# All six chunks normalised into six buffers ahead of the modulation; gate and decay sums between the first head's projections

**Profiler page.** The page is one execution under the profiler, slowest core; times in us unless marked ns, Lnnn a source line. Parts: engine busy times, 40 slices in busy tenths (PEclk is TensorE's granted clock), DMA queues, the critical chain, the costliest instruction groups (busy, mean ns, idle before and its releaser), DMA issues.

```text
span 2227.4 us, 45578 instructions
## 1 busy us (share of the span) xinstructions
PE 1831.2 (82%) x16061; PEld 1007.9 (45%) x16062; DVE 833.5 (37%) x2146; ACT 605.2 (27%) x1177; POOL 485.8 (22%) x749
## 2 busy tenths in 40 slices
PE   3678889888898886857889997889988698998880
PEld 2456757667575664442333432333333243333330
DVE  2446666566665653221223121222222122222226
ACT  3222222322223230112333232332323233233231
POOL 4332614326143250000111110111111011111113
PEclk8789999999999996958999998999999899999995
DMA  9312012020120123319997969979889958979985
GB/s 309 111 59 76 23 53 66 9 75 19 57 66 9 57 76 145 148 64 376 385 407 290 352 250 390 398 279 369 315 317 403 410 216 345 380 285 404 405 325 191
DMA packets 144026, 496.47 MB, mean 223 GB/s; under 512 B 13264, under 2 KB 56345, under 8 KB 111129
## 3 DMA queue, kind: packets, MB, share of 16 engines
q1 hardware_dynamic: 119346, 455.03, 52.9%
q0 software_dynamic: 8256, 27.40, 3.7%
q10 hardware_dynamic: 16391, 13.60, 1.9%
HBM read 481.43 MB, written 22.94 MB: 226 GB/s over the span
## 4 chain that ended last, share of the span: by engine, by line
PE 65%; DMA 12%; DVE 12%; issue 6%; ACT 3%; SPq 1%; POOL 1%; ACTq 0%; DVEq 0%; POOLq 0%
PE psum L1824 17%; PE psum L1848 13%; PE psum L1513 8%; DMA ring<-in_moe_w_gu 5%; DMA a_front<-xs,tok_now 4%; PE psum L1573 3%; PE psum L1566 3%; PE psum L1740 2%; PE psum L1523 2%; PE psum L1781 2%; PE psum L1797 2%; DMA ys<-a_front 2%; PE psum L1581 1%; PE psum L1664 1%; PE psum L1684 1%
## 5 line engine op out<-in xcount | busy, mean ns | idle before, releaser
L1824 PE MATMUL psum<-ring,a_front 128*32 128x512 f32 x5056 | 590.0, 606 | 51.5 <-issue 25.7
L1848 PE MATMUL psum<-ring,a_front 128*32 128x256 f32 x5056 | 327.9, 419 | 12.8 <-POOL a_front L649 10.7
L1824 PEld LDWEIGHTS psum<-ring,a_front 128*32 128x32 f32 x5056 | 154.8, 111 | 383.0 <-issue 339.2
L1513 PE MATMUL psum<-a_front,ring 128*128 128x512 f32 (+1 forms) x640 | 267.7, 532 | 3.3 <-ACT decays L715 2.2
L1848 PEld LDWEIGHTS psum<-ring,a_front 128*32 128x32 f32 x5056 | 177.3, 120 | 148.9 <-issue 68.6
L630 POOL COPY tok_now<-tok_of 32x1 uint32 (+1 forms) x81 | 14.4, 178 | 812.2 <-PE psum L1781 651.2
L585 POOL TENSOR_TENSOR ring<-ring,lvl 128x384 f32<-128x384 f32 x96 | 108.1, 1126 | 315.9 <-DVE ring L1050 315.9
L891 ACT ACT_TABLE_LOAD x79 | 101.4, 1283 | 275.2 <-PE psum L1824 275.0
L1392 DVE TENSOR_TENSOR a_front<-a_front,psum 128x256 f32 x79 | 33.3, 421 | 351.9 <-PE psum L1853 348.7
L1378 DVE TENSOR_TENSOR a_front<-a_front,psum 128x512 f32<-128x512 f32 x79 | 54.3, 687 | 279.4 <-PE psum L1831 279.4
L1513 PEld LDWEIGHTS psum<-a_front,ring 128*128 128x128 f32 x640 | 111.2, 200 | 40.2 <-issue 32.4
(11 more groups left out here) (283 smaller groups left out, 2440.1 us busy)
## 6 DMA issues: line engine op xcount, KB each, us to landing
ring<-in_moe_w_gu SPq DMA_DIRECT2D x128, 2048.0 KB, 17.3
ring<-in_moe_w_down SPq DMA_DIRECT2D x64, 2048.0 KB, 20.3
ring<-in_ada_w SPq DMA_DIRECT2D x12, 2048.0 KB, 10.2
ring<-in_gdn_w_in SPq DMA_DIRECT2D x32, 512.0 KB, 5.3
ys<-a_front ACTq DMA_DIRECT2D x316, 32.0 KB
ys<-in_x POOLq DMA_DIRECT2D x1, 8192.0 KB, 31.8
ring<-in_gdn_w_out SPq DMA_DIRECT2D x1, 4096.0 KB, 13.0
x_sb<-in_x ACTq DMA_DIRECT2D x1, 2048.0 KB, 8.7
```

Source lines behind the costliest of these rows:

```text
L1513: ins = mm(b[:, 0:n_tok], win[:, q, k, :], hT[:, k, lo:lo + n_tok], start=(k == 0), stop=(k == KT - 1))
L1824: ins = mm(bank[q // 2][j * BLK:(j + 1) * BLK, :], xT[:, 2 * q + k, :], w[:, k, :, j * QC:(j + 1) * QC], start=(q % 2 == 0 and k == 0), st ...
L1848: ins = mm(bank[2 + q][j * BLK:(j + 1) * BLK, 0:QC], act_now[:, 4 * q + k, :], w[:, k, j * QC:(j + 1) * QC], start=(k == 0), stop=(q == 0 ...
```

**Old kernel.**

| what | value |
|---|---|
| median of 3 runs | 2225.7 us (2225.53 to 2227.95) |
| profiled execution | 2229.21 us, span 2227.4 us |
| TensorE | busy 1831.2 us (82%) |
| VectorE | busy 833.5 us (37%) |
| ScalarE | busy 605.2 us (27%) |
| GpSimd | busy 485.8 us (22%) |
| mean granted TensorE clock | 0.911 of full |
| chain that ended last | PE 65%, DMA 12%, DVE 12%, issue 6% |

**Reference program.**

```python
mx = jnp.split(silu_c @ ada_w[i] + ada_b[i], 6, axis=-1)
hx = _modulate(_rmsnorm(x, norm_mix_g[i]), sh1x, sc1x)      # h * (1 + scale) + shift
hc = _modulate(_rmsnorm(xc, norm_mix_g[i]), sh1c, sc1c)
...
def project(h):
    p = h @ w_in
    qkv = jax.nn.silu(_centred_dwconv(p[..., :o_z], conv_w))
    ...
    g = (-a_decay * jax.nn.softplus(ga + dtb)).transpose(2, 0, 3, 1)
    beta = jax.nn.sigmoid(gb).transpose(2, 0, 3, 1)
    return q, k, v, z, beta, g
...
g = jnp.cumsum(g.reshape(B, H, n, C), axis=-1)              # the decay sums
```

**Modification.** All six chunks are scaled in one go, into six buffers; four of these are the slot of the later modulation weights, whose load now waits until the last chunk is turned. The turns wait for the scaling of their chunk and for the banks. On TensorE the gate sums follow the first head's keys, and the decay sums follow its values; they use banks 6 and 5 where they used banks 0 and 1. On ScalarE the keys and context keys are evacuated ahead of the decay exponentials, and the values, context values and queries stay behind them and behind the bias copy.

```diff
@@ -221,7 +221,7 @@
         win = carve(SLOT, 7 * SLOT).rearrange("p (q k n) -> p q k n", q=4, k=KT)
         first_ada = [carve(SLOT, i * SLOT).rearrange("p (k n) -> p k n", k=KT) for i in range(4)]
         ctx_sb = carve(NC * D, 4 * SLOT).rearrange("p (c d) -> p c d", c=NC)
-        xn = [carve(D), carve(D)]
+        xn = [carve(D), carve(D)] + [ring[:, 6 * SLOT + i * D:6 * SLOT + (i + 1) * D] for i in range(4)]
         junk = carve(D, 5 * SLOT)
         rows = carve(2 * P)
         wgate = carve(KT * 32).rearrange("p (k n) -> p k n", k=KT)
@@ -402,7 +402,7 @@
         AE = Signal(sem("end_scalar"), [x for i in range(NL) for x in (("ss", i), ("sq", i))])
         s_out = sem("output_stored")
 
-        FV_MOD, FV_U, FV_GB, FV_G = 6, 11, 12, 15
+        FV_MOD, FV_U, FV_GB, FV_G = 10, 11, 12, 15
         adaw_view = ada_w[0].rearrange("(k p) n -> p k n", p=P)
         win_view = w_in[0].rearrange("(k p) n -> p k n", p=P)
 
@@ -437,6 +437,7 @@
                 rr = slice(r * E, (r + 1) * E)
                 sp.dma_start(bias_rows[rr, 0:2 * FF], b_gu[0]).then_inc(s_brows, 16)
                 sp.dma_start(bias_rows[rr, 2 * FF:3 * FF], b_down[0]).then_inc(s_brows, 16)
+            sp.wait_ge(fb_full[2], 2)
             sp.dma_start(adaw, adaw_view[:, :, 2048:2560]).then_inc(ada_loaded, 16)
             with sp.Fori(0, H - 1) as h:
 
@@ -700,29 +701,31 @@
                                                ACT.Identity, scale=ada_mod[:, k, s:s + 1], bias=ada[:, k, s:s + 1])
                 ins.then_inc(fa_drained[i % 2], 1)
 
+            SPANS = {"k": (pre_k, CTX + 6, SEQ), "kc": (pre_k, 2, CTX), "v": (pre_v, CTX + 6, SEQ), "vc": (pre_v, 2, CTX),
+                     "q": (pre_q, 2, SEQ)}
+            flat = lambda a: a.rearrange("p c n -> p (c n)")
+
+            def evacuate(h, tag):
+                dst, col, n_tok = SPANS[tag]
+                b = pb.wait_full(act, h, tag)
+                pb.release(nc.scalar.activation(dst[:, col:col + n_tok], b[:, 0:n_tok], ACT.Copy), tag)
+
             act.wait_ge(s_small, 48)
             mark(nc.scalar.activation(rates[:, 32:48], rates[:, 0:16], ACT.Exp))
             act.wait_ge(s_fv, FV_U)
             chain(nc.scalar.activation(ga[1], ga[0], ACT.Abs))
             chain(nc.scalar.activation(ga[1], ga[1], ACT.Exp, scale=-1.0))
             mark(nc.scalar.activation(ga[1], ga[1], ACT.Ln, bias=1.0))
+            evacuate(0, "k")
+            evacuate(0, "kc")
             act.wait_ge(s_fps, 5)
             for i in range(3):
                 mark(nc.scalar.activation(decays[:, 24 + 12 * i:36 + 12 * i, :],
-                                          bank[1][:, 96 * i:96 * i + 96].rearrange("p (q h) -> p q h", h=H),
+                                          bank[5][:, 96 * i:96 * i + 96].rearrange("p (q h) -> p q h", h=H),
                                           ACT.Exp))
             act.wait_ge(s_fv, FV_GB)
             mark(nc.scalar.activation(decays[:, 12:24, :].rearrange("p (d c) h -> p d c h", d=2),
                                       ga[3].rearrange("p c (d h) -> p d c h", d=2), ACT.Sigmoid))
-            SPANS = {"k": (pre_k, CTX + 6, SEQ), "kc": (pre_k, 2, CTX), "v": (pre_v, CTX + 6, SEQ), "vc": (pre_v, 2, CTX),
-                     "q": (pre_q, 2, SEQ)}
-            flat = lambda a: a.rearrange("p c n -> p (c n)")
-
-            def evacuate(h, tag):
-                dst, col, n_tok = SPANS[tag]
-                b = pb.wait_full(act, h, tag)
-                pb.release(nc.scalar.activation(dst[:, col:col + n_tok], b[:, 0:n_tok], ACT.Copy), tag)
-
             def decay(h, g):
                 b = pb.wait_full(act, h, ("dt", g))
                 pb.release(nc.scalar.activation(flat(gam[:, 3 * g:3 * g + 3]), b[:, 0:3 * P], ACT.Exp), ("dt", g))
@@ -819,7 +822,7 @@
 
             act.wait_ge(s_bias, 2)
             nc.scalar.activation(bias[E:2 * E, :], bias_rest[E:2 * E, :], ACT.Copy).then_inc(s_mid, 1)
-            for tag in ("k", "kc", "v", "vc", "q"):
+            for tag in ("v", "vc", "q"):
                 evacuate(0, tag)
             act.wait_ge(s_mid, 1)
             act.wait_ge(s_bias, 5)
@@ -944,23 +947,17 @@
             chain(V.reciprocal(stat[:, 16:22], stat[:, 8:14]))
             for i in range(C):
                 src = ctx_sb[:, i] if i < NC else x_sb[:, i - NC]
-                if i >= 2:
-                    dve.wait_ge(fb_full[(i - 2) % 3], (i - 2) // 3 + 1)
-                    dve.wait_ge(fa_full[i % 2], (i - 2) // 2 + 1)
-                mark(V.tensor_scalar(xn[i % 2], src, stat[:, 16 + i:17 + i], None, ALU.mult))
-                if i == 1:
-
-                    dve.wait_ge(s_fps, 3)
-                    dve.wait_ge(s_fs, 8)
-                    chain(V.tensor_tensor(ada[:, 0:16, :], bank[0][:, 128:160].rearrange("p (a s) -> p a s", s=2),
-                                          cols[:, 33:49].unsqueeze(2).to_broadcast([P, 16, 2]), ALU.add))
-                    chain(V.scalar_tensor_tensor(ada_mod[:], ada[:, 8:16, :], 1.0,
-                                                 cols[:, 16:24].unsqueeze(2).to_broadcast([P, 8, 2]),
-                                                 ALU.add, ALU.mult))
-                    assert n[0] == FV_MOD
-                if i >= 1:
-                    for j in ([0, 1] if i == 1 else [i]):
-                        evac_front(j)
+                mark(V.tensor_scalar(xn[i], src, stat[:, 16 + i:17 + i], None, ALU.mult))
+            dve.wait_ge(s_fps, 3)
+            dve.wait_ge(s_fs, 8)
+            chain(V.tensor_tensor(ada[:, 0:16, :], bank[0][:, 128:160].rearrange("p (a s) -> p a s", s=2),
+                                  cols[:, 33:49].unsqueeze(2).to_broadcast([P, 16, 2]), ALU.add))
+            chain(V.scalar_tensor_tensor(ada_mod[:], ada[:, 8:16, :], 1.0,
+                                         cols[:, 16:24].unsqueeze(2).to_broadcast([P, 8, 2]),
+                                         ALU.add, ALU.mult))
+            assert n[0] == FV_MOD
+            for i in range(C):
+                evac_front(i)
 
             for a in (pre_q[:, 0:2], pre_q[:, SEQ + 2:SEQ + 4], pre_k[:, 0:2], pre_k[:, CTX + 2:CTX + 6],
                       pre_k[:, CTX + SEQ + 6:CTX + SEQ + 8], pre_v[:, 0:2], pre_v[:, CTX + 2:CTX + 6],
@@ -973,7 +970,7 @@
                     fa_drained[2] if part else s_gcopy, 1)
             dve.wait_ge(s_fps, 4)
             dve.wait_ge(s_small, 48)
-            psg = bank[0][:, 192:384].rearrange("p (c n) -> p c n", c=C)
+            psg = bank[6][:, 0:192].rearrange("p (c n) -> p c n", c=C)
             mark(V.tensor_tensor(ga[0], psg[:, :, 0:16], rates[:, 16:32].unsqueeze(1).to_broadcast([P, C, 16]),
                                  ALU.add))
             assert n[0] == FV_U, n[0]
@@ -1462,14 +1459,14 @@
                              group_sum[:, 0:2], start=True, stop=True)
             fstep(ins)
             for i in range(C):
-                pe.wait_ge(s_fv, 3 + i if i < 2 else FV_MOD + i - 1)
+                pe.wait_ge(s_fv, 3 + i)
                 if i >= 2:
                     pe.wait_ge(fa_drained[i % 2], (i - 2) // 2 + 1)
                 if i >= 3:
                     pe.wait_ge(fb_drained[i % 3], 1)
                 for k in range(KT):
                     b = fa[i % 2] if k < 4 else fb[i % 3]
-                    ins = tr(b[:, (k % 4) * P:(k % 4 + 1) * P], xn[i % 2][:, k * P:(k + 1) * P], ident[:])
+                    ins = tr(b[:, (k % 4) * P:(k % 4 + 1) * P], xn[i][:, k * P:(k + 1) * P], ident[:])
                     if k == 3:
                         ins.then_inc(fa_full[i % 2], 1)
                 ins.then_inc(fb_full[i % 3], 1)
@@ -1483,22 +1480,6 @@
                     g = slice(32 * (k % 4), 32 * (k % 4) + 32)
                     ins = mm(bank[6 + part][g, 0:n_tok], wgate[:, k, :], hT[:, k, lo:lo + n_tok], start=(k < 4), stop=(k >= 4))
                 ins.then_inc(fa_full[2] if part else s_gfull, 1)
-            for i in range(C):
-                pe.wait_ge(fa_drained[2] if i // 4 else s_gcopy, 1)
-                ins = mm(bank[0][:, 192 + 32 * i:224 + 32 * i], gate_rows[:, i * P:(i + 1) * P], group_sum,
-                         start=True, stop=True)
-            fstep(ins)
-
-            pe.wait_ge(s_fv, FV_G)
-            pe.wait_ge(s_pool, 9)
-            for j, (mf, mb) in enumerate(((tri[:, LE], tri[:, GE]), (tri[:, GT], tri[:, LT]), (ones[:], ones[:]))):
-                for d, m in enumerate((mf, mb)):
-                    ins = mm(bank[1][:, 96 * j + 48 * d:96 * j + 48 * d + 48], m,
-                             decays[:, 6 * d:6 * d + 6, :], start=True, stop=True)
-            fstep(ins)
-            pe.wait_ge(s_fs, 18)
-            pe.wait_ge(s_pads, 1)
-
             WIN = {"q": 0, "k": 1, "v": 2, "kc": 1, "vc": 2}
 
             def projection(h, *tags):
@@ -1706,7 +1687,22 @@
                 scan_steps(h, side)
                 before_core(h + 1, side)
 
-            advance(projection(0, "k", "kc", "v", "vc", "q"), 99)
```

(32 more changed lines are left out.)

**Outcome.** New time over old: 0.9896, so faster.

The kernel after takes 2203.32 us (median of 4 runs, 2199.8 to 2213.06) against 2225.61 us (4 runs, 2224.28 to 2227.95): 22.3 us less, ratio 0.9896 with a 95% interval of 0.9869 to 0.9923. The profiled execution is the longest of the four, 2213.06 us with a span of 2211.2 us, so its span is only 16.2 us shorter than the one before.

A forecast was written before the change was run, and what follows sets the result against it. The prediction took one chain through TensorE, ScalarE and VectorE to bound the kernel where the change acts. Queries ending near 95.5 instead of 116.25 gave 20.7 us, 21.3 with the clock, so 2204.4 us, range 2199 to 2210.

The forecast's parts named there:

- my sum: Front through queries: queries end near 95.5 instead of 116.25, 20.7 us saved, put at 21.3 with fewer low-clock passes.
- 0.6 for the clock: TensorE: fewer passes at the low clock because it pauses less, raising the saving from 20.7 to 21.3 us.
- GpSimd's operations for the scalings: Front: VectorE's scaling stretches to 5.87 us during GpSimd's long bias operations; TensorE waits 7.25 us for it.
- a gap of 10.24 us: Between gate sums at 76.23 and projections at 86.47, TensorE works under 5 us of 10.24.
- The pace of the front: Chunks follow TensorE's turns, about 1.9 us each; gate projection starts near 52.5, not 70.95, 18.5 us earlier.
- where I had put 58: End of the gate projection, after a start near 52.5: near 58.
- The queries' bank: Shared with values, evacuated behind decay exponentials, table loads and bias copy; free near 88, TensorE stands about 3 us.
- they end just behind the queries: VectorE's convolutions, about 15 us, start near 84 and end just behind the queries, which end near 95.5.
- The collision that I named as the way to a loss: Later evacuations, convolutions and GpSimd's decay rows collide, heads and experts held by transfers: 2232 us; chance of slower 0.02.
- That the gain reaches the end: Everything later starts relative to the front's chain, so what is saved there should reach the end; tail unchanged.

**Why the prediction was right, and in which steps it was not.**

I predicted 2204.4 us in a range of 2199 to 2210; the median is 2203.32 us. The total held, partly by luck. In this part, "at the first head's core" means the distance from the moment at which the modulation is known (VectorE's first operation on its sums) to the first TensorE operation of that core, the turning of the keys. It is 82.18 us in the kernel before and 54.36 us in the kernel after, 27.8 us less, where my sum had 20.7, and 21.3 with 0.6 for the clock. Of the 7.1 us between 20.7 and 27.8, 4.1 are a faster front and gate projection, and 3.0 are faster projections with a shorter wait ahead of the queries. But the medians differ by 22.3 us, not 27.8; the missing 5.5 us lie within the interval of the ratio and no cause was found for them. So a sum that was 6.5 us short met a measured gain that was 5.5 us short of its trace, and the forecast came within 1.1 us.

**The main cause: the front's two-buffer order and what GpSimd did to it.** In the kernel before, a chunk was scaled, turned and evacuated before the next was scaled, and the gate projection came 30.37 us after the modulation was known; with six buffers it comes after 10.55 us. Of these 20 us, 9.0 were a collision. Four scalings from SBUF to SBUF took 0.74, 2.29, 3.06 and 5.87 us, the long ones beside GpSimd's bias operations, and with GpSimd held back until the gate rows were copied all four took 0.74 us and the gate projection came 8.98 us earlier. The other 11 us went with the serial order, which the buffers remove, and with the higher clock that followed. With GpSimd held back until the softplus was written, in both kernels, six buffers against two brought the gate projection from 20.15 us to 10.37. How much of that is order and how much clock was not separated. The later load of the modulation weights came with the buffers each time, and no run holds it alone. With the buffers and with GpSimd held back until the softplus was written, but the sums where they had been, the kernel took 2206.83 us against 2227.86, ratio 0.9898 (0.9872 to 0.9924), which can't be told from the change's 0.9896, though its first head's core comes 5.5 us later (59.86 against 54.36).

**What the placement of the sums was worth depends on a second collision, which I did not see.** I had named GpSimd's operations for the scalings, but not for the softplus behind them. I treated the placement as a gap of 10.24 us in which TensorE works under 5. With two buffers that was near: the placement alone gave a ratio of 0.9982 (0.9962 to 1.0002), and 7.0 us at the first head's core. With six buffers it gave 12.75 us there (54.36 against 67.11 us behind the modulation). The buffers alone move the softplus into GpSimd's operations, where three VectorE operations took 0.66, 2.76 and 5.98 us and held the decay sums; that kernel reached only 0.995. In the kernel after, the softplus still meets GpSimd, with 1.17 and 2.76 us for 0.26 each, but TensorE is at the projections meanwhile and doesn't wait. Taking the collision away by GpSimd's later start instead gives 7.25 of those 12.75 us. So the two halves of the change aren't independent, and a sum of the two alone (15.1 and 7.0 us at the first core) falls short of the 27.8 us that they give together.

**The pace of the front: the step was mis-sized.** I let TensorE's turns, about 1.9 us a chunk, set the pace. With TensorE kept busy the granted clock rose from 0.50 to full on the way (0.68 over the 8.7 us of the turns, 1.00 behind them), a turn took 1.06 us, and ScalarE's evacuation, 1.45 us a chunk, set the pace. The gate projection took 2.79 us for a predicted 5.35, for the same reason. I had allowed 0.6 us in all for the clock. Against that the profiled execution knew its modulation 4.3 us later than the one before. So the gate projection ended at 58.2, where I had put 58, and that agreement is luck. The faster gate projection isn't certain either: in one of the four traces with six buffers it took 4.39 us, at a granted clock of 0.62, behind a front that was as busy.

**The clock at the start of the chain is not the change's.** The 32 small matmuls of the modulation's sums took 3.7 to 4.2 us in four of the eight traces, at a granted clock of 0.86 to 1.00, and 6.99 us in the other four, at 0.50. Both occur with two buffers and with six. That is an offset of about 4 us between single executions, to be taken out before two traces are compared.

**The queries' bank: right, and worth little.** I expected a wait of about 3 us behind the decay exponentials and the 2.76 us bias copy; it was 2.20 us, and the passes after it took 8.80 us where some 7 would do. With the values evacuated ahead of the copy both were gone, but the first head's core began only 1.6 us earlier, since VectorE's convolutions then ended last. I had written that they end just behind the queries; they ended at 95.6 and the queries at 92.7.

**The collision that I named as the way to a loss did come, and cost nothing.** I had written that the convolutions and GpSimd's decay rows could collide. In the kernel after, the convolutions of the context keys, 0.35 and 2.05 us before, took 1.11 and 3.95 us, beside a transfer that GpSimd issues and its decay rows. VectorE lost 2.7 us, but TensorE was at the queries meanwhile.

**That the gain reaches the end: right, with noise on top.** From the first turned keys to the output projection it takes 756.0 to 757.0 us in seven of the eight traces, and 761.5 with the six buffers and GpSimd held back until the softplus was written, which I didn't follow up. From there to the end it takes 1341.6 to 1355.0 us, with no relation to what was changed. The kernel after has the longest of these, in its profiled run, and that is where 6.9 of the 23.1 us went that it still had at the output projection. The chain of waits (start, us, engine and line, passes) shows one such place, the same 64 passes of one expert block in the kernel before and after:

```profile
1464.60 3.66 PE psum L1848 x64
```

```profile
1441.92 5.35 PE psum L1844 x64
```

The advance was 22.7 us ahead of this block and 21.0 behind it. Further on it fell to 17.8 and rose again to 19.5. What stays open is a smaller matter. At the first core the traces promise 27.8 us for the whole change, 15.1 for the buffers alone, 11.7 for two buffers with GpSimd held back until the softplus was written, and 22.3 for six buffers with the same wait. The medians give 22.3, 13.6, 7.7 and 21.0. For all but the third the interval reaches to the promise; for the third it ends at 10.9 us. One trace of each kernel doesn't tell whether the kernel before was lucky in its front.

**How the collision works.** That a VectorE operation waits until a GpSimd operation is over is told by equal lengths: a copy of 96 elements from SBUF to SBUF took 5.98 us beside a GpSimd operation of 5.98. Operations that read PSUM are free of it: during GpSimd's operation from 64.12 to 70.12 in the kernel after, VectorE's addition from PSUM at 66.56 took 0.26 us, and the evacuations of the front took 1.36 to 1.37 us in all cases. The Trainium skill, "SBUF — State Buffer", section "SBUF: two separate sides", calls the port pair that VectorE and GpSimd share "an **exclusive lock**, not a bandwidth split": whoever starts first, a GpSimd operation or a VectorE operation in a 2-port mode or with two SBUF inputs (this last only against a GpSimd operation that reads SBUF), has it for the whole instruction. By that rule scalings and copies that run in a 2-port mode and softplus operations with two SBUF inputs are exposed, and the evacuations from PSUM are not. The traces agree, with the lengths just given; that the scalings and copies run in a 2-port mode is inferred from this, as no row names the mode.

**What to carry to other kernels.**

When a stage on the critical path is moved in time, look at what another engine does at the new time too: the six buffers freed the scalings from GpSimd's 3 to 6 us operations and pushed the softplus into them. Before a chain is restructured, try one wait on the engine that is in the way: 7.7 us could be had so without the buffers and 21.0 with them, against the change's 22.3. The point of the wait decides: with GpSimd held only until the gate rows were copied, the kernel before took 2230.67 us against 2228.76. When two traces are compared, count from an event that the change can't touch.

**What the runs showed that was not expected.**

- A VectorE operation between SBUF and SBUF that starts beside a running GpSimd operation ended only with it or just behind it, however small it was: 0.21 us became 5.98 us. GpSimd's own operation is hardly longer for it, 6.32 us beside scalings and 6.00 alone.
- A kept-busy front pays twice: with 8.31 of 8.7 us busy the clock went from 0.50 to full, and the gate projection behind it took 2.79 us for 5.35 (in one of four such traces 4.39). Behind a wait of 2.20 us the passes were slow again (8.80 us for some 7), with a granted clock of 0.72 in that stretch.
- From the output projection to the end, which no kernel of the study changes, the eight traces differ by up to 13.4 us, more than half of what this change gives.
